# The pre-norm of the second feed-forward moved behind its gate and up products

### What is the reference?

```python
def rmsnorm(x, g):
    xf = x.astype(jnp.float32)
    y = xf * lax.rsqrt(jnp.mean(jnp.square(xf), axis=-1, keepdims=True) + EPS)
    return (y * g.astype(jnp.float32)).astype(x.dtype)

def half_ffn(x, pre_g, post_g, w_gate, w_up, w_down):
    h = rmsnorm(x, pre_g)
    u = jax.nn.silu(h @ w_gate) * (h @ w_up)
    return x + 0.5 * rmsnorm(u @ w_down, post_g)

def merge_branches(x, o_a, o_b, g_a, g_b, post_g, w_proj_a, w_proj_b, w_out):
    y = (g_a * (o_a @ w_proj_a) + g_b * (o_b @ w_proj_b)) @ w_out
    return x + rmsnorm(y, post_g)

# in layer_prompt and layer_sample
x = merge_branches(x, o_a, o_b, ga, gb, p['mix_post_g'], p['w_proj_a'], p['w_proj_b'], p['w_out'])
x = half_ffn(x, p['ffn2_pre_g'], p['ffn2_post_g'], p['ffn2_w_gate'], p['ffn2_w_up'], p['ffn2_w_down'])
```

### What was edited?

The gain alone is applied to x before the gate and up products; 1/rms is multiplied onto the evicted gate and up tiles by VectorE (one 128x260 operation for each of the 22 tiles), and ScalarE's Silu and GpSimd's product wait for it. The squares of x are taken after the split of h, and their sum on TensorE stands at `silu2` of the first tile. For the two post-norms, the sum over one tile of squares stands behind each `out` and `down2` product, two products later, instead of all eight after the last. The gate and up tiles now lie in one tensor.

```diff
+        both2 = t6("gate_up_own", [P, 2, 4, NO], F32)
+        g2, up2 = both2[:, 0, :, :], both2[:, 1, :, :]
...
-        OWN_FREED = [("out", 0), ("out", 1), ("down2", 0)]
+        OWN_FREED = [("out", 0), ("out", KD - 1), ("down2", 0)]
+        SECOND_SUM = [s for s in PRODUCTS if s[0] in ("gate2", "up2")][KD - 1]
+        both_scaled = S("own_both_scaled")
...
+        def pe_own_sum(pe, n, k):
+            pe.wait_ge(on_sq, KD * n + k + 1)
+            return pe.matmul(own_sum(n), ones[:, :], sq_own[:, k, :], start=(k == 0), stop=(k == KD - 1))
...
                 elif kind == "silu2":   (GpSimd)
                     f = step[1]
                     pool.wait_ge(g2_done, f + 1)
-                    pool.wait_ge(emptied["dve"], PRODUCTS["up2", f].empty)
+                    pool.wait_ge(both_scaled, f + 1)
...
                 elif kind == "own_norms":   (ScalarE)
                     for n, gain, post in own_kinds(step[1]):
-                        if not post:
-                            for k in range(KD):
-                                act.wait_ge(on_x, 1 + k // (KD // 2))
-                                act.activation(sq_own[:, k, :], x_own[:, k, :], ACT.Square).then_inc(on_sq, 1)
-                        act.wait_ge(on_sum, n + 1)
-                        act.activation(root_o[:, :], own_sum(n), ACT.Sqrt, bias=eps_c[:, 0:1], scale=1.0 / D
-                                       ).then_inc(on_root, 1)
-                        if not post:
+                        if post:
+                            act.wait_ge(on_sum, n + 1)
+                            act.activation(root_o[:, :], own_sum(n), ACT.Sqrt, bias=eps_c[:, 0:1], scale=1.0 / D
+                                           ).then_inc(on_root, 1)
+                        else:
                             for part in range(2):
-                                act.wait_ge(on_normed, 1 + part)
+                                act.wait_ge(on_scaled, KD + 1 + part)
                                 act.activation(h4[:, OWN_HALVES[part], 0, :], y_f[:, OWN_HALVES[part], :], ACT.Copy
                                                ).then_inc(on_hi, 1)
+                            for k in range(KD):
+                                act.activation(sq_own[:, k, :], x_own[:, k, :], ACT.Square).then_inc(on_sq, 1)
...
                 elif kind == "silu2":   (ScalarE)
                     f = step[1]
-                    act.wait_ge(emptied["dve"], PRODUCTS["gate2", f].empty)
+                    if f == 0:
+                        act.wait_ge(on_sum, 2)
+                        act.activation(root_o[:, :], own_sum(1), ACT.Sqrt, bias=eps_c[:, 0:1], scale=1.0 / D
+                                       ).then_inc(on_root, 1)
+                    act.wait_ge(both_scaled, f + 1)
                     act.activation(g2[:, f % 4, :], g2[:, f % 4, :], ACT.Silu).then_inc(g2_done, 1)
...
+                elif kind == "silu2":   (VectorE)
+                    f = step[1]
+                    if f == 0:
+                        dve.wait_ge(on_root, 2)
+                        dve.reciprocal(rinv_o[:, :], root_o[:, :]).then_inc(on_rinv, 1)
+                        dve.wait_ge(on_rinv, 2)
+                    dve.wait_ge(emptied["dve"], PRODUCTS["up2", f].empty)
+                    part = both2[:, :, f % 4, :]
+                    dve.tensor_tensor(part, part, rinv_o[:, :].unsqueeze(1).broadcast_to([P, 2, NO]), ALU.mult
+                                      ).then_inc(both_scaled, 1)
...
                 elif kind == "own_norms":   (TensorE)
-                    for n, gain, post in own_kinds(step[1]):
-                        pe.wait_ge(emptied["dve"], PRODUCTS[OWN_FREED[n]].empty)
-                        for k in range(KD):
-                            pe.wait_ge(on_sq, KD * n + k + 1)
-                            last = pe.matmul(own_sum(n), ones[:, :], sq_own[:, k, :], start=(k == 0), stop=(k == KD - 1))
-                        last.then_inc(on_sum, 1)
+                    pe_own_sum(pe, 2 * step[1], KD - 1).then_inc(on_sum, 1)
+                elif kind == "own_square" and step[2]:
+                    pe_own_sum(pe, 0 if step[1] == "out" else 2, step[2] - 1)
+                elif step == ("silu2", 0):
+                    pe.wait_ge(emptied["dve"], PRODUCTS[OWN_FREED[1]].empty)
+                    for k in range(KD):
+                        last = pe_own_sum(pe, 1, k)
+                    last.then_inc(on_sum, 1)
                 elif kind in ("gate2", "up2"):
                     pe_ready(pe, step)
                     if step == ("gate2", 0):
+                        pe.wait_ge(h4_ready, 2)
+                    if step == SECOND_SUM:
                         pe.wait_ge(on_root, 2)
-                        pe.wait_ge(h4_ready, 2)
                     pe_own(pe, step, KD, lambda k: h4[:, k, :, :], P)
```

More of the change, by code:

```diff
@@ L676, in build @@
         m_t = t6("merge_t", [P, MERGE_SLOTS, 2, NO], F32)
-        g2, up2 = t6("gate_own", [P, 4, NO], F32), t6("up_own", [P, 4, NO], F32)
+        both2 = t6("gate_up_own", [P, 2, 4, NO], F32)
+        g2, up2 = both2[:, 0, :, :], both2[:, 1, :, :]
         uf2 = t6("u_f_own", [P, 4, NO], F32)
@@ L1279, in wait_rinv @@
             eng.wait_ge(emptied["act"], PRODUCTS["mix_row", (c1 - 1) // QUART].empty)
-        on_sq, on_sum, on_root, on_rinv, on_normed, on_x, on_hi, h4_ready = (S("own_" + n) for n in (
-            "squares", "sums", "roots", "recips", "normed", "x", "high", "h_ready"))
-        OWN_FREED = [("out", 0), ("out", 1), ("down2", 0)]
+        on_sq, on_sum, on_root, on_rinv, on_x, on_hi, h4_ready = (S("own_" + n) for n in (
+            "squares", "sums", "roots", "recips", "x", "high", "h_ready"))
+        OWN_FREED = [("out", 0), ("out", KD - 1), ("down2", 0)]
+        SECOND_SUM = [s for s in PRODUCTS if s[0] in ("gate2", "up2")][KD - 1]
+        both_scaled = S("own_both_scaled")
         on_scaled, on_post = S("own_scaled"), S("own_post_normed")
@@ L2490, in _ @@
                                                   .broadcast_to([P, KD // 2, NO]), ALU.mult).then_inc(on_scaled, 1)
+                        if not post:
+                            for part in range(2):
+                                at = OWN_HALVES[part]
+                                dve.wait_ge(on_hi, part + 1)
+                                dve.tensor_tensor(h4[:, at, 1, :], y_f[:, at, :], h4[:, at, 0, :].bitcast(F32),
+                                                  ALU.subtract).then_inc(h4_ready, 1)
+                            continue
                         dve.wait_ge(on_root, n + 1)
@@ L2499, in _ @@
                             dve.tensor_tensor(t, t, rinv_o[:, :].unsqueeze(1).broadcast_to([P, KD // 2, NO]), ALU.mult
-                                              ).then_inc(on_post if post else on_normed, 1)
+                                              ).then_inc(on_post, 1)
                         for part in range(2):
                             at = OWN_HALVES[part]
[L2503 to L2509, removed]
+                            dve.wait_ge(on_post, n + part + 1)
+                            dve.tensor_tensor(x_own[:, at, :], x_own[:, at, :], y_f[:, at, :], ALU.add).then_inc(on_x, 1)
                 elif kind == "gate2":
@@ L2513, in _ @@
                     dve_add_half(dve, step, up2[:, step[1] % 4, :], (up2_half, step[1] + 1))
+                elif kind == "silu2":
+                    f = step[1]
[7 more added lines that the diff above has]
+                                      ).then_inc(both_scaled, 1)
                 elif kind == "low2":
```

### Where does the old version spend its time?

One profiled execution on the slowest core, in us unless ns is written; L12 is line 12 of the kernel. 1 busy time (PEld: TensorE's weight loads), 2 busy tenths in 40 slices (PEclk: granted clock), 3 DMA queues, 4 the chain that ended last, 5 costly groups with the idle time before them and its releaser, 6 DMA issues. The chain is left out here.

```text
span 1347.9 us, 17496 instructions; the slowest of 8 cores (1334.7 to 1347.9 us)
## 1 busy us (share of the span) xinstructions
PE 1236.3 (92%) x6574; PEld 1048.4 (78%) x6574; DVE 807.0 (60%) x1259; ACT 546.2 (41%) x1002; POOL 277.0 (21%) x300
## 2 busy tenths in 40 slices
PE   2999989999999999999989999989999987779997
PEld 1777767787878777878778788778888876769997
DVE  5675564555555465645536896756444483667874
ACT  3535233231323131322235655544332443567773
POOL 4600114231313132222310001000012351401100
PEclk9899999999999999999989998989998987779999
DMA  6222210202212121111035242322225546547881
GB/s 214 70 86 71 63 32 32 75 32 76 80 34 99 48 68 47 65 47 63 32 104 192 64 98 84 93 92 87 65 66 147 172 146 196 169 128 226 286 263 70
DMA packets 43119, 137.55 MB, mean 102 GB/s; under 512 B 7809, under 2 KB 11594, under 8 KB 41916
## 3 DMA queue, kind: packets, MB, share of 16 engines
q1 hardware_dynamic: 32144, 113.27, 26.2%
q0 software_dynamic: 5472, 11.85, 3.3%
q10 hardware_dynamic: 5420, 11.31, 2.8%
HBM read 134.02 MB, written 5.91 MB: 104 GB/s over the span
## 5 line engine op out<-in xcount | busy, mean ns | idle before, releaser
L786 DVE TENSOR_TENSOR w_lo<-w_raw,w_hi 128x1024 fp32r<-128x1024 f32 (+2 forms) x247 | 265.0, 1086 | 125.5 <-ACT w_hi L778 119.8
L778 ACT ACTIVATE w_hi<-w_raw 128x1024 fp32r<-128x1024 f32 (+2 forms) x247 | 218.1, 901 | 110.7 <-PE ps L861 75.4
L859 PE MATMUL ps<-h,w_hi 128*128 128x512 f32 (+3 forms) x480 | 190.0, 396 | 17.7 <-DVE w_lo L786 10.2
L861 PE MATMUL ps<-h,w_lo 128*128 128x512 f32 (+3 forms) x480 | 187.4, 390 | 0.0
L860 PE MATMUL ps<-h,w_hi 128*128 128x512 f32 (+3 forms) x480 | 187.3, 390 | 0.0
L786 DVE TENSOR_TENSOR w_lo<-factor_sums,w_hi 128x512 fp32r<-128x512 f32 x72 | 49.8, 691 | 154.1 <-ACT w_hi L778 153.8
L859 PEld LDWEIGHTS ps<-h,w_hi 128*128 128x128 f32 x480 | 91.9, 191 | 42.4 <-DVE w_lo L786 15.1
L892 PE MATMUL ps<-block,w_hi 128*128 128x512 f32 x288 | 114.5, 398 | 9.3 <-DVE product_sums L1012 9.3
L2367 DVE TENSOR_TENSOR acc<-acc,ps 128x512 f32<-128x512 f32 x144 | 94.5, 684 | 39.2 <-PE ps L861 39.2
L778 ACT ACTIVATE w_hi<-factor_sums 128x512 fp32r<-128x512 f32 x72 | 44.3, 626 | 178.6 <-PE ps L861 93.6
L894 PE MATMUL ps<-block,w_lo 128*128 128x512 f32 x288 | 113.9, 396 | 0.0
(11 more groups left out here) (365 smaller groups left out, 2641.7 us busy)
## 6 DMA issues: line engine op xcount, KB each, us to landing
w_raw<-w_chunks SPq DMA_DIRECT2D x207, 512.0 KB, 4.4
x_again<-x_t ACTq DMA_DIRECT2D x4, 1024.0 KB, 8.6
x_quarter<-x_t ACTq DMA_DIRECT2D x3, 1024.0 KB, 16.6
w_raw<-w_chunks SPq DMA_DIRECT2D x8, 384.0 KB, 4.8
buf_b<-cache_b POOLq DMA_DIRECT2D x4, 512.0 KB, 3.8
h_scaled<-bias_rows POOLq DMA_DIRECT2D x14, 128.0 KB, 4.1
cache_rows<-cache_b ACTq DMA_DIRECT2D x4, 384.0 KB
x_quarter<-x_t SPq DMA_DIRECT2D x1, 1024.0 KB, 16.2
```

What stands on the lines that cost most here:

```text
L778: last = act.activation(dst(hi_of), src, ACT.Copy)
L786: last = dve.tensor_tensor(dst(lo_of), src, dst(hi_of).bitcast(F32), ALU.subtract)
L859: pe.matmul(out, hi, r_hi, start=(first and n == 0), stop=False, skip_group_check=not (first and end))
L861: last = pe.matmul(out, lo, r_hi, start=False, stop=(end and n == tiles - 1), skip_group_check=not (first and end))
```

### What were the times without the change?

| what | value |
|---|---|
| three timed executions | 1351.29, 1374.96, 1429.94 us |
| the profiled execution's own time | 1349.68 us |
| its span on the slowest core (core 3) | 1347.9 us |
| spans of the eight cores | 1334.7 to 1347.9 us |
| TensorE matmul busy, share of the span | 1236.3 us, 92% |
| TensorE weight loads | 1048.4 us, 78% |
| VectorE | 807.0 us, 60% |
| ScalarE | 546.2 us, 41% |
| GpSimd | 277.0 us, 21% |
| mean DMA rate | 102 GB/s |

### Faster or slower?

Run time went up by 1.7%.

Timed beside the kernel before, the changed kernel takes 1.0169 times as long, with a 95% interval of 1.0118 to 1.0220. Its four times are 1372.64 to 1379.61 us (median 1374.28), and its profiled execution took 1375.53 us where that of before took 1349.68. It is slower by about 23 us (0.0169 x 1350); I had forecast 11. The interval lies clear of no change, but reaches over 2%, so whether the change costs more than 2% is not settled. The ratio compares fast executions with fast ones, so the two slow ones of the kernel before, 1374.96 and 1429.94 us, don't count in it.

What follows compares the result with a forecast made beforehand. TensorE, busy 20.00 of 20 us at full clock, was taken to bound gate and up. 2 us gained and 13 lost made about 11 us slower: 1349.7 becomes about 1361 profiled, 1363 timed, between 1347 and 1383.

Steps and rivals of the forecast that it cites:

- the loop: In the 22 gate and up rounds: Silu's new wait closes a chain through ScalarE and VectorE, about 4.5 to 4.8 us.
- The gap between the out products and the first gate product: Between out and gate products: the first gate product needs no pre-norm any more, so about 5.2 us go.
- The sum moved behind the first up product: In gate and up: the pre-norm's sum joins a stream that TensorE bounds, costing 1.9 us at full clock.
- the sums behind each product: In out and down2: streams some 1.2 us longer each, ends shorter by half of that; 1.2 us back in all.
- The splits were to fall behind: In gate and up: rounds longer than TensorE's put the splits behind by some 0.9 us a round, 19 us in all.
- the five chunks of look-ahead absorb about 6, and TensorE waits for weights for the other 13.: In gate and up: of the splits' 19 us, the lead hides about 6; TensorE stalls for the other 13.
- Down2 is bound by TensorE and gives nothing back.: In down2, after gate and up: TensorE sets the pace, so none of the 13 us lost is regained there.

### Why the prediction had the loop right and the loss too small by half

The main cause of the measured loss is the place of one wait. ScalarE's Silu used to wait for the gate tile alone; in the changed kernel it waits for VectorE's multiply of both tiles, which stands behind a low split and the up add in VectorE's order, and ScalarE's next high split stands behind Silu. That closes a loop of 4.76 us a round, for 22 rounds, where TensorE needs 3.71. With the whole computation kept and only Silu, the high copy and the low subtraction moved one round later, the kernel took 0.9967 times the time before (0.9926 to 1.0009), against 1.0169 for the changed kernel (1.0118 to 1.0220).

- **The gap between the out products and the first gate product was to shrink by 5.2 us.** Right: it went from 14.5 to 9.2 us.
- **The sum moved behind the first up product was to cost 1.9 us, the sums behind each product 1.2.** Right in size. The moved sum's matmuls span 2.00 us in the trace of the changed kernel. With Silu moved, gate and up took 85.4 us against 84.1, and down2 41.5 against 40.5. With only the sums behind the products put back after the last one, out and down2 were 1.1 and 0.9 us shorter, the end of the kernel 0.5 and the gap 0.2 us longer. Added up over the stages of the kernel with Silu moved, all that isn't the loop comes to a gain of about 2 us, as forecast.
- **The loop was forecast at 4.5 to 4.8 us a round.** Its length was right: the chain of waits shows 4.76. Its members were right only in part, which is some luck: the forecast counted two high splits and one low split, and the trace shows one high split (0.96 us in the chain) and two low splits (1.23 and 1.13), as ScalarE's other high split runs beside VectorE. It is a matter of order, not of work: with the 22 multiplies kept but nobody waiting for them the time was 1.0016 of before (0.9981 to 1.0051), with VectorE busy 19.79 of 20 us; with the wait kept and the multiplies gone the round was 4.29 us and the time 1.0077 (1.0043 to 1.0112). The Trainium skill, PSUM — Partial Sum Buffer, section "Engine vs sequencer instructions", says that the queues of ScalarE, VectorE and GpSimd are strictly first in, first out; the trace agrees: ScalarE stood idle for about 2.02 us ahead of Silu in every round but the first, and the next high split started only behind Silu and the copy after it.
- **The splits were to fall behind by some 0.9 us a round, 19 us over the stage.** Too small by 4 us: 4.76 less 3.71 is 1.05 us, 23.1 us over 22 rounds.
- **"the five chunks of look-ahead absorb about 6, and TensorE waits for weights for the other 13."** This is the step that failed. Within gate and up it looks nearly right: TensorE waited 11.5 us for weights there (12.3 with down2), and the stage lost 14.3 us to the loop (99.7 us against 85.4 with Silu moved), so the lead hid 8.8 of the 23.1. But it only put that off. Down2's first product reads the last tiles of u, and these leave the loop only when its last rounds are done; TensorE waited 3.9 us for them, and down2 lost 8.9 us (50.4 against 41.5). The two stages lost 23.2 us together: in the net nothing was absorbed. With the splits three, five and six chunks ahead, gate and up took 104.3, 99.7 and 98.8 us, and both stages together 150.5, 150.1 and 150.2.
- **"Down2 is bound by TensorE and gives nothing back."** This failed with it. On core 0 down2 lost 8.1 us to the loop (49.6 against 41.5): 3.9 were the wait for u and 0.8 a wait for weights. Most of the rest is the clock. After the wait for u the granted clock was 0.50 for 5.55 us on that core, and 1.00 after it; by estimate, 5.55 us at half speed cost about 2.8. The Trainium skill, TensorE: Matmul & The Clock Gate, Part 1, names two states of the clock, idle or cold at 1.2 GHz and busy or warm at 2.4 GHz; the trace agrees, as 0.50 and 1.00 of full speed are these two. No run isolates the clock's share. If it is 2.8 us, the waits made about 20.4 of the 23.2 us, 2.7 less than 22 full rounds, so that the sum meets 23.1 so closely is in part luck.

In the sum: forecast -2 and +13, which is 11 us; measured by stages -2 and +23, which is 21. Of the 10 us missing 4 are the round's length and 6 the lead. The timed 23 us hold 2 more that the stages don't explain; the part of the kernel ahead of the out products, which the change leaves alone, was 3.5 us longer in that execution.

### What carries over to other kernels?

When an operation gets a new wait, write out the order of both engines and follow the chain round once: if it comes back to its start without passing the engine that bounds the stage, its length is the new round, however idle the engines are. Here the look-ahead of such a loop mostly set where the loss showed, as a later stage needed the loop's last result and collected it. So price a loop at (loop - pace) x rounds and subtract a lead only if nothing behind waits for the last round. The cure here was to skew the list by one step: with Silu, the high copy and the low subtraction taken a round later, the same work made TensorE wait for no weight and no tile of u.

### What did the runs show of the hardware that I had not expected?

With the multiplies kept and nobody waiting for them, GpSimd's product and VectorE's low subtraction ran at the same time, and both were stretched (timeline, core 0):

```profile
1246.46 0.66 POOL L2058 TENSOR_TENSOR u_f_own<-gate_up_own 128x130 f32<-128x130 f32 x1 [2.96 <-DVE gate_up_own L1909]
1246.71 0.56 DVE L2538 TENSOR_TENSOR u_own<-u_f_own,u_own 128x130 fp32r<-128x130 f32 x1
```

In the changed kernel they take 0.46 and 0.29 us. With Silu a round later GpSimd's product ran mostly beside VectorE's add, which reads PSUM, and took 0.46 to 0.47 us, with the add at 0.28. The Trainium skill, GPSIMD Engine Reference, lists in section "1. Specifications" that GpSimd shares its interfaces to the on-chip memory with VectorE, and that they contend with VectorE's instructions of two such inputs; these rows agree. No run here isolates it, and that kernel as a whole took 1.0016 times the kernel before (0.9981 to 1.0051).
